# Seven quarter products for the last feed-forward matrix, and a reordered attention loop

**Trace summary.** How to read it: one execution, slowest core, us unless ns; L and a number is a source line. 1 busy time by engine, 2 the same in 40 slices (tenths; PEclk the granted TensorE clock), 3 DMA queues, 4 the chain that set the end, 5 groups by cost and what they waited for, 6 DMA issues and landing times.

```text
span 1620.2 us, 25518 instructions
## 1 busy us (share of the span) xinstructions
PE 1316.0 (81%) x11452; PEld 892.2 (55%) x11452; DVE 352.9 (22%) x777; ACT 165.3 (10%) x330; POOL 40.2 (2%) x84
## 2 busy tenths in 40 slices
PE   5997977656656666565565999999999999999998
PEld 4784555433333333333333776788444786888843
DVE  2335232111111111111112122223544201100001
ACT  4113100000000000000001032200111100100000
POOL 1201000000000000000000000000000000000000
PEclk8999999988888888888888999999999999999999
DMA  9949589999999999999999422224434343544441
GB/s 369 384 174 321 204 365 427 431 431 430 433 428 432 432 428 433 431 430 433 428 431 411 173 104 105 104 104 156 140 120 148 112 156 104 170 148 151 156 155 52
DMA packets 86584, 447.32 MB, mean 276 GB/s; under 512 B 3916, under 2 KB 35824, under 8 KB 72064
## 3 DMA queue, kind: packets, MB, share of 16 engines
q1 hardware_dynamic: 84256, 441.20, 68.1%
q10 hardware_dynamic: 1008, 3.74, 0.6%
q0 software_dynamic: 1264, 1.55, 0.4%
HBM read 445.41 MB, written 1.06 MB: 276 GB/s over the span
## 4 chain that ended last, share of the span: by engine, by line
issue 86%; PE 9%; DMA 2%; DVE 1%; POOL 1%; POOLq 0%; ACT 0%; DVEq 0%; SPq 0%
PE PS L1472 3%; DMA mem<-in_w_mod 2%; PE PS L1458 2%; PE PS L1541 2%; PE PS L1405 1%; PE PS L1397 0%; DVE mem L911 0%; PE PS L1602 0%; PE PS L1643 0%; ACT mem L635 0%; DVE mem L921 0%; PE PS L1511 0%; DVE mem L952 0%; PE PS L1481 0%; DVEq L912 0%
## 5 line engine op out<-in xcount | busy, mean ns | idle before, releaser
L1643 PE MATMUL PS<-mem 128*32 128x192 f32 x4096 | 183.5, 333 | 108.7 <-DMA mem<-in_w_up 54.7
L1651 PE MATMUL PS<-mem 128*32 128x256 f32 x1536 | 143.8, 550 | 125.5 <-DMA mem<-in_w_down 119.7
L1643 PEld LDWEIGHTS PS<-mem 128*32 128x32 f32 x4096 | 138.8, 112 | 156.7 <-issue 68.8
L1686 PE MATMUL PS<-mem 128*128 128x256 f32 (+1 forms) x768 | 174.5, 387 | 0.8 <-DVE mem L1150 0.8
L1651 PEld LDWEIGHTS PS<-mem 128*32 128x32 f32 x1536 | 64.0, 153 | 197.4 <-DMA mem<-in_w_down 130.2
L1686 PEld LDWEIGHTS PS<-mem 128*128 128x128 f32 x768 | 146.2, 192 | 25.4 <-DVE mem L1150 1.2
L1989 PE MATMUL PS<-mem 128*128 128x256 f32 x640 | 138.3, 379 | 0.0
L1989 PEld LDWEIGHTS PS<-mem 128*128 128x128 f32 x640 | 121.5, 190 | 16.5
L1869 PE MATMUL PS<-mem 128*128 128x512 f32 x224 | 98.4, 594 | 0.7 <-ACT mem L772 0.7
L1994 PE MATMUL PS<-mem 128*128 128x512 f32 x176 | 75.7, 592 | 0.0
L1869 PEld LDWEIGHTS PS<-mem 128*128 128x128 f32 x224 | 41.9, 190 | 53.3 <-issue 51.8
(11 more groups left out here) (307 smaller groups left out, 1195.1 us busy)
## 6 DMA issues: line engine op xcount, KB each, us to landing
mem<-in_w_gate SPq DMA_DIRECT2D x32, 3072.0 KB, 37.9
mem<-in_w_up SPq DMA_DIRECT2D x32, 3072.0 KB, 40.9
mem<-in_w_down SPq DMA_DIRECT2D x32, 3072.0 KB, 38.7
mem<-in_w_in SPq DMA_DIRECT2D x26, 2048.0 KB, 8.3
mem<-in_w_mod SPq DMA_DIRECT2D x12, 2048.0 KB, 16.6
mem<-in_w_ffn_in SPq DMA_DIRECT2D x22, 1024.0 KB, 6.7
mem<-in_w_ffn_out SPq DMA_DIRECT2D x5, 2048.0 KB, 7.8
mem<-in_w_ret_out SPq DMA_DIRECT2D x4, 2048.0 KB, 8.1
```

What stands on the lines that cost most here:

```text
L1643: last = mm(PS[32 * gg:32 * gg + 32, 2 * h + 1, 192 * j:192 * j + 192], xTe[:, h, c, :], w[:, o:o + 192], start=c == 0 and j == 0, stop=c ...
L1651: last = mm(PS[32 * gg:32 * gg + 32, 2 * h, 0:256], hTe[:, h, j, :], slots[:, 3 * h + 2, o:o + 256], start=j == 0, stop=j == JE - 1, skip_ ...
L1686: last = mm(PS[:, bank, off:off + n], w[:, c, col:col + P], rhs(c), start=c == 0, stop=c == KD - 1, skip_group_check=True)
```

**Starting point.**

| | before |
|---|---|
| median of three runs | 1622.56 us (1618.27 to 1754.11) |
| profiled execution, own time | 1622.08 us |
| its span | 1620.2 us |
| TensorE busy | 1316.0 us (81%) |
| VectorE busy | 352.9 us (22%) |
| ScalarE busy | 165.3 us (10%) |
| granted TensorE clock, mean of the execution | 0.943 |
| window 132 to 166 us (attention): TensorE / VectorE / ScalarE busy | 23.88 / 20.76 / 15.35 us |
| same window, granted clock, share of the DMA engines | 0.95, 1.02 |
| window 250 to 400 us (experts): DMA share, GB/s | 1.01, 431 |
| window 1538 to 1614 us (last matrix): TensorE / VectorE busy | 76.00 / 4.05 us |

**Task.**

```python
# first block
def attend(q, k, v):                      # 8 heads of 64, 2 key/value heads, 512 keys
    s = jnp.einsum('bqgrd,bkgd->bgrqk', q, k) * (HEAD_DIM ** -0.5)
    p = jax.nn.softmax(s, axis=-1)
    return jnp.einsum('bgrqk,bkgd->bqgrd', p, v)
def short_conv(gb, gc, u, conv_w):
    v = gc * u
    vp = jnp.pad(v, ((0, 0), (1, 1), (0, 0)))
    y = conv_w[0] * vp[:, :-2] + conv_w[1] * vp[:, 1:-1] + conv_w[2] * vp[:, 2:]
    return gb * y
def merge_out(a, cv, attn_g, conv_g, w_out):
    return jnp.concatenate([head_rms(a, attn_g, N_HEADS), head_rms(cv, conv_g, CONV_HEADS)], axis=-1) @ w_out
# x_new = x + gt1 * merge_out(...);  x_new = x_new + gt2 * hier_moe(...)   (32 experts, width 768)
...
# second block, h has 16 meta tokens ahead of the 256
def swiglu(hn, w_ffn_in, w_ffn_out):      # D_FF = 2816, w_ffn_out is 2816 x 1024
    a, b = jnp.split(hn @ w_ffn_in, 2, axis=-1)
    return (jax.nn.silu(a) * b) @ w_ffn_out
def second_block(...):
    ...
    ff = swiglu(rmsnorm(h, norm_ffn_pre[l]), w_ffn_in[l], w_ffn_out[l])
    h = h + rmsnorm(ff, norm_ffn_post[l])
    return h[:, N_META:]
```

**Patch.** In the attention loop, the scores of a pair are made one pair earlier (the third pair's before the loop), VectorE takes a pair's maximum before the copy of the current pair and divides the next pair after it, and the convolution's four products with its gain are made one in each of the first four turns instead of all in the second. Before the loop, the convolution's head mean moves ahead of the last block of the modulation.

In the last matrix, two neighbouring blocks j of rows by two token tiles are taken as a 2 x 2 matrix of tiles, and likewise the weights, 2 blocks of rows by 2 column halves. Seven products replace eight, in seven PSUM banks. VectorE makes the sums of the inputs (out_sums) and of the weights (out_weights, in three sets of buffers that lie over memory no longer used) and adds the seven results at the end. The squares for the last norm are taken from the sums in SBUF instead of PSUM.

```diff
--- before.py
+++ after.py
@@ -58,7 +58,8 @@
 
 
 FIRST_STEP, N_UNITS = 11, 38
-FO_ROUNDS, FO_TAIL = 4, 16
+FO_CHUNKS, FO_MAIN = 6, 4
+FO_FROM = 1 + 4 * RH
 N_STEPS = SH // 2
 
 
@@ -203,11 +204,13 @@
         shared = tail.take(FB * TOK)
         yrT = shaped(shared[:, 0:16 * TOK], 16, TOK)
         gT = shaped(shared, FB, TOK)
+        at_pairs = tail.at
         qR, kR = tail.take(KD, TOK), tail.take(KD, LK)
         merged = qR
         vbuf = tail.take(2, TT, RDV)
         vmbuf = tail.take(2, RDV)
         vS, vmS = shaped(vbuf.rearrange("p a b c -> p (a b c)"), TT, D), flat(vmbuf)
+        at_yr = tail.at
         yr = tail.take(2, TT, RDV)
         ysbT = shaped(mem[:, at_expert:at_expert + KD * TOK], KD, TOK)
         gates = tail.take(2 * KD, TOK)
@@ -229,6 +232,11 @@
         consts2 = late.take(CC_N)
         K2 = {n: consts2[:, o:o + w] for n, (o, w) in CC.items()}
         mixpost = late.take(D)
+        fo_w = [[shaped(mem[:, o:o + 2 * CW], 2, CW) for o in range(at_pairs + 6 * CW * i, at_pairs + 6 * CW * (i + 1), 2 * CW)]
+                for i in range(2)] + [[shaped(consts2[:, o:o + 2 * CW], 2, CW) for o in range(0, 6 * CW, 2 * CW)]]
+        fo_x = shaped(mem[:, at_yr:at_yr + 2 * FB * P], FB // 2, 4, P)
+        fo_rows = [flat(vmbuf), flat(sTm)]
+        fo_m1, fo_u2, fo_u3, fo_u4 = [flat(ysbT)[:, CW * i:CW * i + CW] for i in range(4)]
         lateb = Region(at_bias, 8 * P + KD * 32 + KD * NR + 256)
         ff_tmp = lateb.take(2, 2 * TOK)
         final_g = flat(ff_tmp)
@@ -299,6 +307,14 @@
         w_fo = A["w_ffn_out_2"].rearrange("(c p) n -> p c n", p=P)
         seconds = []
         C2 = {}
+
+        def fo_combined(what, i=0):
+
+            if what == "x":
+                return FO_FROM + i + 1 + (i == FB // 2 - 1)
+            if what == "w":
+                return FO_FROM + FB // 2 + i + (1 if i else 0)
+            return FO_FROM + FB // 2 + FO_CHUNKS + 1 + ("row0", "c22", "c21").index(what)
 
         def stream(name, i, src, dims, done, value):
 
@@ -547,9 +563,9 @@
             power_of_halves(rstd[:, 12:13], (12, 15), "mixsq_done", 2).then_inc(S["mix_rstd"], 1)
             g.wait_ge(S["nsq_done"], 2)
             power(rstd[:, 9:10], sumsq[:, 9:10], 1, 1.0 / D).then_inc(S["n_rstd"], 1)
-            g.wait_ge(S["fosq_done"], 1)
+            g.wait_ge(S["fosq_done"], 2)
             power(rstd[:, 13:14], sumsq[:, 13:14], 1, 1.0 / D).then_inc(S["fo_rstd"], 1)
-            power_of_halves(rstd[:, 14:15], (14, 15), "fosq_done", 2).then_inc(S["fo_rstd"], 1)
+            power_of_halves(rstd[:, 14:15], (14, 15), "fosq_done", 3).then_inc(S["fo_rstd"], 1)
 
 
         @block.scalar
@@ -639,7 +655,7 @@
 
                 a.wait_ge(S["pv_psum"], 4 * t + 4)
                 if t == 0:
-                    a.wait_ge(S["conv_done"], 1)
+                    a.wait_ge(S["conv_done"], CV)
                 a.activation(sqA[:, t, :], PS[:, 6 + t, :], ACT.Square).then_inc(S["asq_done"], 1)
 
             softmax_rows(0)
@@ -818,9 +834,15 @@
                 if j >= 2:
                     a.wait_ge(S["ff_ready"], j - 1)
                 a.activation(ff_tmp[:, j % 2, :], PS[:, 2 * (j % 2), :], ACT.Silu).then_inc(S["ff_silu"], 1)
-            a.wait_ge(S["fo_psum"], FO_ROUNDS + 2)
-            whole_square(flat(PS[:, 4:6, :]), 13, "fosq_done")
-            half_squares("fo_psum", FO_ROUNDS + 3, (14, 15), "fosq_done")
+            a.wait_ge(S["fo_psum"], FO_MAIN + 1)
+            a.activation(fo_m1, PS[:, 4, :], ACT.Copy).then_inc(S["fosq_done"], 1)
+            a.wait_ge(S["combined"], fo_combined("row0"))
+            whole_square(fo_rows[0], 13, "fosq_done")
+            for what, col, o in (("c22", 14, 1), ("c21", 15, 0)):
+                a.wait_ge(S["combined"], fo_combined(what))
+                a.drain()
+                a.activation(flat(sT)[:, 0:CW], fo_rows[1][:, CW * o:CW * o + CW], ACT.Square,
+                             accum_out=sumsq[:, col:col + 1]).then_inc(S["fosq_done"], 1)
             a.wait_ge(S["out_ready"], 3)
             a.dma_start(out[P:2 * P, CW:D], xrow[:, 1, CW:D]).then_inc(S["out_done"], 16)
 
@@ -946,18 +968,16 @@
                 v.tensor_tensor(modB[:, 4 * half:4 * half + 4, :], shaped(PS[:, 4 + half, :], 4, P), bias[:, 4 * half:4 * half + 4, :],
                                 ALU.add).then_inc(S["modB_rows"], 1)
             for p in range(N_PAIRS):
+                if p + 2 < N_PAIRS:
+                    row_max(p + 2)
+                v.wait_ge(S["pT_psum"], p + 1)
+                v.tensor_copy(pT[:, p % 2, 0, :], PS[:, 4, :]).then_inc(S["pT_evac0"], 1)
                 if 1 <= p < N_PAIRS - 1:
                     divided(p + 1)
-                v.wait_ge(S["pT_psum"], p + 1)
-                v.tensor_copy(pT[:, p % 2, 0, :], PS[:, 4, :]).then_inc(S["pT_evac0"], 1)
-                if p + 2 < N_PAIRS:
-                    row_max(p + 2)
-                if p == 1:
+                if p < CV:
                     v.wait_ge(S["convsd_done"], 1)
-                    for m in range(CV):
-                        last = v.scalar_tensor_tensor(mixT[:, CV + m, :], yT[:, m, :], V["conv_out_g"][:, m:m + 1], sqT[:, m, :],
-                                                      ALU.mult, ALU.mult)
-                    last.then_inc(S["conv_done"], 1)
+                    v.scalar_tensor_tensor(mixT[:, CV + p, :], yT[:, p, :], V["conv_out_g"][:, p:p + 1], sqT[:, p, :],
+                                           ALU.mult, ALU.mult).then_inc(S["conv_done"], 1)
 
             v.wait_ge(S["ld_rowmods"], 48)
             v.scalar_tensor_tensor(scale_pc, scale_pc, 1.0, norm2_pc, ALU.add, ALU.mult)
@@ -1367,17 +1387,75 @@
             joined(1, 11, slice(0, D), "h_ready")
             ffn_normed(1)
             ffn_turned(1)
+            def out_sums(j):
+
+                (a11, a21), (a12, a22) = [[gT[:, 2 * j + r, P * t:P * t + P] for t in range(TT)] for r in range(2)]
+                s1, s2, s3, s4 = [fo_x[:, j, k, :] for k in range(4)]
+                v.drain()
+                v.tensor_tensor(s1, a21, a22, ALU.add)
+                v.tensor_tensor(s3, a11, a21, ALU.subtract)
+                v.drain()
+                v.tensor_tensor(s2, s1, a11, ALU.subtract)
+                v.drain()
+                v.tensor_tensor(s4, a12, s2, ALU.subtract).then_inc(S["combined"], 1)
+
+            def out_weights(i):
+
+                if i >= 3:
+                    v.wait_ge(S["fo_psum"], i - 2)
+                chunk2_landed(v, "fo", i)
+                n = min(4, FB - 4 * i) // 2
+                w = chunk2("fo", i).rearrange("p (q r) n -> p q r n", r=2)
+                (b11, b12), (b21, b22) = [[w[:, :, r, CW * u:CW * u + CW] for u in range(2)] for r in range(2)]
+                t3, t2, t4 = [part[:, 0:n, :] for part in fo_w[i % 3]]
+                v.tensor_tensor(t3, b22, b12, ALU.subtract)
+                v.drain()
+                v.tensor_tensor(t2, t3, b11, ALU.add)
+                v.tensor_tensor(b12, b12, b11, ALU.subtract)
+                v.drain()
+                v.tensor_tensor(t4, b21, t2, ALU.subtract).then_inc(S["combined"], 1)
+
             for j in range(FB // 2):
+                if j == FB // 2 - 1:
+                    out_weights(0)
                 v.wait_ge(S["ff_silu"], j + 1)
                 v.tensor_tensor(flat(gT[:, 2 * j:2 * j + 2, :]), ff_tmp[:, j % 2, :], PS[:, 2 * (j % 2) + 1, :], ALU.mult)\
                     .then_inc(S["ff_ready"], 1)
-            for o in range(2):
-                gained(0, o, "fosq_done", 1, ffnpost)
+                out_sums(j)
+            for i in range(1, FO_CHUNKS):
+                out_weights(i)
+
+            def product_added(value, copy, bank, dst):
+
+                v.wait_ge(S["fo_psum"], FO_MAIN + value)
+                return v.tensor_tensor(dst, copy, PS[:, bank, :], ALU.add)
+
+            def out_gained(t, o):
+
+                part = slice(CW * o, CW * o + CW)
+                v.tensor_tensor(hnrow[:, t, part], fo_rows[t][:, part], ffnpost[:, part], ALU.mult)
+
+            v.wait_ge(S["fosq_done"], 1)
+            product_added(2, fo_m1, 5, fo_rows[0][:, 0:CW])
+            product_added(3, fo_m1, 6, fo_u2)
+            v.drain()
+            product_added(4, fo_u2, 7, fo_u4)
+            v.drain()
+            product_added(5, fo_u4, 2, fo_rows[0][:, CW:D]).then_inc(S["combined"], 1)
+            v.drain()
+            out_gained(0, 0)
+            out_gained(0, 1)
+            product_added(6, fo_u4, 3, fo_rows[1][:, CW:D]).then_inc(S["combined"], 1)
+            product_added(6, fo_u2, 3, fo_u3)
+            v.drain()
+            out_gained(1, 1)
+            product_added(7, fo_u3, 0, fo_rows[1][:, 0:CW]).then_inc(S["combined"], 1)
+            v.drain()
+            out_gained(1, 0)
             v.wait_ge(S["fo_rstd"], 1)
             joined(0, 13, slice(0, D), "out_ready")
-            for o in range(2):
-                gained(1, o, "fosq_done", 2 + o, ffnpost)
```

(62 more changed lines are left out.)

**Effect.** Run time went down by 1.1%.

| | before | after |
|---|---|---|
| median | 1622.34 us (4 runs) | 1602.89 us (4 runs, 1600.48 to 1603.60) |
| profiled execution, span | 1620.2 us | 1598.7 us |
| TensorE busy | 1316.0 us | 1302.3 us |
| VectorE busy | 352.9 us | 395.3 us |

The ratio is 0.9886, with a 95% interval of 0.9864 to 0.9908: 1.1% faster, 19.5 us by the medians. The ratio compares means (18.5 us apart) and leaves out one run of the kernel before, which took 1754.11 us.

The account below looks back on a forecast made before the run. The prediction took the order of work on one core's engines to set the time in both changed places. Attention, last matrix and longer end gave 1622.6 - 5 - 9.5 + 1.5 = 1609.6 us; it predicted 1609.5 us, range 1603 to 1616.

Parts of the forecast that it names:

- The experts pass on what the attention saves: Experts' stage: paced by weight transfers, but the next are issued when the attention releases them, so savings should reach the end.
- The ring of the attention loop: Attention loop: scores and maximum one pair ahead take the exponentials out of the 4.62 us per pair, leaving about 3.5 us.
- the attention term: Attention: 5 us saved, counted from five full rings, the convolution's products given back, and earlier work before the loop.
- five rings: Attention loop: five full rings, shortened from 4.62 to about 3.5 us each, save 5.5 us.
- 1.2 for the convolution: Attention loop: the convolution's products, spread over four rings, give back about 1.2 us, estimated from half a 0.68 us copy.
- VectorE's own work: Attention loop: what stays in a ring, 3.1 us plus small gaps, about 3.5 us.
- Ahead of the loop: Before the attention loop: the earlier head mean and scores give 0 to 2 us.
- Seven products instead of eight: Last feed-forward matrix: 77 products in place of 88, 11 x 0.86 = 9.5 us less, with VectorE's differences hidden.
- The stated way to a slower kernel: Last matrix: products wait for differences and a free chunk, 5 us at six chunks, about 1639.5 us; slower by over 2%: 0.02.
- The longer end: After the last product: an added 0.7 us addition and row 0's later store, charged at 1.5 us.

**Why the direction was right and the size too small.**

The prediction was 1609.5 us with a range of 1603 to 1616; the kernel got 19.5 us faster (1622.34 to 1602.89 us). The main cause is the attention stage, which became 12 us shorter. The rest is the last matrix, where TensorE spent 9.4 us less and the end took 1.8 us more. With the attention part alone the kernel took 1609.95 us against 1622.86 us, 12.9 us less; with the last matrix alone 1613.95 us, 8.9 us less.

**The experts pass on what the attention saves: right.** The prediction said that the expert stage, though paced by its weight transfers, starts them when the attention releases them. The load behind the attention was issued 11.8 us sooner, and the first expert's large products started 12.0 us sooner. From there to the last matrix, the kernel took 1321.4 us before and 1319.5 us after, 1323.1 us with the attention part alone and 1321.8 us with the last matrix alone. That is scatter in both directions, and the extra 1.9 us of the profiled execution are part of it.

**The ring of the attention loop: the right mechanism.** A ring is the time from one head pair to the next, through all engines. The prediction said that the exponentials stand between the maximum and the division in every pair, and that making scores and maximum one pair earlier takes them out. With VectorE's old order alone put back, a pair took 4.62 us, as before the change, and the kernel 10.1 us more than with it (1612.95 us), which is within 1.0 us of the kernel with no attention change at all (1613.95 us). With the scores alone put back late, the maximum waited for three TensorE steps, a pair took 6.35 us and more, and the kernel 1630.93 us, slower than before the change. So the gain needs both halves: the new order shortens the ring only if the scores are already there, and the early scores do nothing for the old order.

**The size of the attention term: wrong, 5 us where 11.8 us were measured.** This is the step that failed. Its parts are:

- The loop, from the first pair that TensorE turns ("turned pair") to the last, went from 30.05 to 21.50 us, so 8.55 us less, where the prediction had 4.3 (5.5 for five rings less 1.2 for the convolution). VectorE's own work was put at 3.1 us plus gaps, 3.5 us in all. In fact there were no gaps: a pair took 3.0 us without a convolution product and 3.4 us with one. Three of the last five rings had one, which is 1.2 us, the very amount charged (though half of a 0.68 us copy, four times over, is 1.4). The five rings gave 7.0 us net (23.10 to 16.13), 2.7 us more than predicted, nearly all of it from the gaps that were not there. In the kernel before, the four products stood together in one ring (1.67 us) and that ring took 4.62 us like the others: they filled a wait there. The first two rings were left out of the prediction's sum and gave another 1.6 us (6.95 to 5.37).
- Ahead of the loop, the first turned pair starts 1.45 us after the modulation's last record instead of 3.18 us. The prediction allowed 0 to 2 us and counted 0.7. With the head mean put back behind the modulation, the distance was 2.9 us, the early scores of the third pair included. The last records of the modulation and the first and last turned pairs, before the change:

```profile
128.97 0.64 PE L1405 MATMUL PS<-mem 128*32 128x128 f32 x6 [2.33 <-issue]
...
132.79 1.04 PE L1397 MATMUL PS<-mem 128*128 128x128 f32 x8
...
162.84 1.65 PE L1397 MATMUL PS<-mem 128*128 128x128 f32 x8 [2.53 <-DVE mem L952]
```

And after it, up to the first turned pair (the last one starts at 152.59 us):

```profile
127.32 2.32 PE L1483 MATMUL PS<-mem 128*32 128x128 f32 x64
...
131.09 1.09 PE L1475 MATMUL PS<-mem 128*128 128x128 f32 x8 [0.39 <-DVE mem L968]
```

- Behind the loop, TensorE's clock gave 1.4 us (3.48 us to 2.05 us for the same work) that the prediction did not have at all. The windows from the last turned pair to the next stage, before and after (length, TensorE, weight loads, VectorE, ScalarE and GpSimd busy with their counts, granted clock, DMA share, GB/s):

```profile
162.80:166.30 3.50, 3.46 (x24) 2.85 (x24) 0.77 (x2) 0.60 (x1) 0.00 (x0) 0.55 1.08 411
```

```profile
152.60:154.60 2.00, 2.00 (x24) 1.70 (x24) 0.69 (x1) 0.60 (x1) 0.00 (x0) 1.00 0.97 414
```

The same 24 matmul records ran at a granted clock of 0.55 before, near the lower level of 1.2 GHz, and of 1.00 after, the 2.4 GHz level. Ahead of the first window TensorE had waited 0.7 to 1.5 us in every ring and 2.5 us in the last; ahead of the second for at most 0.9 us. With VectorE's old order put back, the window behind the loop (164.2 to 168.8 us) had a granted clock of 0.63. From the last turned pair to the issue of the load behind the attention, the three traces with VectorE's old order took 20.6 us each (before, last matrix alone, old order put back), and three with the new order and the early scores 19.0 us each (after, attention alone, head mean put back). The Trainium skill, "TensorE: Matmul & The Clock Gate", Part 1, says that the clock is gated by how busy TensorE has been recently, and its table has an idle state of 1.2 GHz and a busy one of 2.4 GHz; the granted clocks of 0.55 and 1.00 agree. Denser work before a stretch was worth time inside it.

These three make 8.55 + 1.7 + 1.4 = 11.7 us, rounded, of the 11.8.

**Seven products instead of eight: right.** The prediction had 11 products at 0.86 us, 9.5 us less; TensorE went from 75.7 to 66.3 us. VectorE's differences for one chunk take 5 us (four operations of 1.23 us) against 12 us of products, and the profile shows 0.0 us of idle time before the products. The stated way to a slower kernel, products that wait for their differences, did not happen.

**The longer end: nearly right in size, half wrong in reason.** 1.5 us were charged for an added VectorE operation and a late store of row 0; 1.8 us were measured (5.8 to 7.6 us behind the last product). The last power on GpSimd starts 2.99 us after the last product, where it was 1.30 us. About 0.8 us of that is the addition. Another 0.94 us is a one-element GpSimd operation that took 1.21 us instead of 0.27, while VectorE joined row 0 beside it; with that join held back it took 0.27 us again. The end as a whole gains nothing by holding it back: the last store was then issued 5.45 us behind the last product instead of 5.08.

**What to carry to other kernels.**

Where a loop runs over several engines in a ring, look for the engine that waits with work of a later turn already at hand, and move that work ahead. Here the new period was the sum of VectorE's own operations, with nothing added for gaps (3.0 us, for records that add up to 3.1). Move the producer ahead together with the consumer: each half alone gave nothing or made the kernel slower. Work that was free because it filled a wait, as the convolution's products did, has a price once the wait is gone. Count also the first turns, and the clock of TensorE behind the loop: here, the loop that left TensorE waiting made the stretch after it 1.4 us slower.

**What the runs showed of the hardware.**

A GpSimd operation on one element per partition took 1.21 us while VectorE ran a 1.28 us operation with two inputs from SBUF, and 0.27 us with VectorE idle. Its forerunner, for the other half, took 0.52 us beside a 0.69 us operation with two inputs from SBUF. In the kernel before, the two took 0.27 and 0.19 us, although VectorE ran a 0.69 us operation beside each of them, with one input from SBUF and one from PSUM. The Trainium skill, "SBUF — State Buffer", section "Who interferes with whom", says that a VectorE instruction with two SBUF inputs contends with a GpSimd instruction that reads SBUF; 1.21 and 0.52 us beside such operations, against 0.27 and 0.19 us, agree.

With the scores made late again under VectorE's new order, TensorE waited 2.2 us and then 3.2 us a ring. The granted clock fell from 0.94 (131.5 to 142.2 us) to 0.68 (142.2 to 183 us), and that lengthened the ring: 6.35 us at first, 8.96 us in the next. Waits that had been put at 20 us over the loop cost 27 us (48.5 against 21.5 us).
